# RWKV-7 chunk solver in a hybrid diffusion layer: picking products for the diagonal rows, one scatter per lane, and the keys' first product on VectorE

### What does this kernel compute?

```
def step(S, inp):
    rt, wt, kt, vt, kkt, at = inp
    sa = jnp.einsum('rbhvk,rbhk->rbhv', S, -kkt)
    S = S * wt[..., None, :] + sa[..., None] * (kkt * at)[..., None, :] + vt[..., None] * kt[..., None, :]
    return S, jnp.einsum('rbhvk,rbhk->rbhv', S, rt)
...
k_dir = k[:, :, None, :] * (1 + (a - 1) * k_a)
```

### What was edited?

Three things. First, the expansion of D is gone. TensorE picks row t of every block straight from D, with one product of 128x128 by 48 columns per row; `pick`, eight 128x128 matrices, is made once by a GpSimd copy out of the identity. Seven picks per lane replace one product of 384 columns. In passes over a far round with two lanes, the second lane's picks stand behind the state's product; in the pass over round 0 VectorE solves before it updates the state. Second, the scatter is one instruction of 128 partitions per lane, into ZM; TensorE turns it (12 products) and moves it unturned to the other half of the partitions (12 more), and ScalarE copies both banks in one instruction. Third, the keys' first product moves from GpSimd to VectorE, behind the scatter, and the bonus on GpSimd waits for it. The tables lose `same_block`.

```
-    def spread_pe(pe, n):
+    def spread_pe(pe, n, which):
+        if 0 in which:
+            before(pe, "grown", n)
+        if n == 0:
+            pe.wait_ge(picks_set, 1)
+        for d in which:
+            done(pe, "diagonal", n, d + 1)
+            right = C.D[:, d, :, :].rearrange("p b u -> p (b u)")
+            for t in range(BLOCK - 1):
+                row = BLOCK - 1 - t if d else t
+                mm = nc.tensor.matmul(S.PS[3 + 2 * d][:, t * DIAG_W:(t + 1) * DIAG_W], C.pick[:, row, :], right, start=True, stop=True)
+            mm.then_inc(f["spread"].sem, 1)
...
         if n is not None:
-            spread_pe(pe, n)
+            behind = [1] if r is not None and not is_near(r) and lanes(n) == 2 else []
+            spread_pe(pe, n, [d for d in range(lanes(n)) if d not in behind])
         if r is not None:
             state_pe(pe, r, 0)
+        if n is not None:
+            spread_pe(pe, n, behind)
...
+            for c in range(2):
+                for p in range(NP):
+                    for h in range(2):
+                        x = rows_of(h)
+                        run.append(turned_by(C.ZM[x, d, p, c, :], x, S.PS[2 + 2 * d][x, side(c, p)]))
+                        run.append(one(S.PS[3 + 2 * d][rows_of(1 - h), side(c, p)], ident[x, x], C.ZM[x, d, p, c, :]))
...
     def first_act(act, n, d):
         done(act, "t_turned", n, d + 1)
-        nc.scalar.copy(C.TW[:, d, 0, :, :, :].rearrange("p q c n -> p (q c n)"), bank(2 + 2 * d)).then_inc(f["first"].sem, 1)
+        nc.scalar.copy(C.TW[:, d, :, :, :, :].rearrange("p a c q n -> p a (c q n)"),
+                       S.PSALL[:, 2 + 2 * d:4 + 2 * d, 0:2 * HW]).then_inc(f["first"].sem, 1)
...
+    def k_dir_dve(dve, n, d):
+        done(dve, "ka", n, d + 1)
+        k = C.KT[:, d, :, :]
+        nc.vector.tensor_tensor(k, k, S.CZ[:, 0:3, tokens_at(n, d)], ALU.mult).then_inc(f["k_dir"].sem, 1)
...
-        link(dve, nc.vector.tensor_reduce(out, kept.rearrange("p b (q u) -> p b u q", u=BLOCK), AX.X, ALU.add))
-        shape = [P, 2 * NP, BLOCK, BLOCK]
-        nc.vector.tensor_tensor(C.rows[:, d, :, :, :], C.D[:, d, :, :].unsqueeze(2).to_broadcast(shape),
-                                C.place[:, d, :].unsqueeze(1).unsqueeze(3).to_broadcast(shape), ALU.mult).then_inc(f["expanded"].sem, 1)
+        nc.vector.tensor_reduce(out, kept.rearrange("p b (q u) -> p b u q", u=BLOCK), AX.X, ALU.add).then_inc(f["diagonal"].sem, 1)
...
-        for h in range(2):
-            x = rows_of(h)
-            shape = [N, 2 * NP, N // BLOCK, BLOCK]
...
+        shape = [P, 2 * NP, N // BLOCK, BLOCK]
+        inv = C.X[:, d, :, ::-1] if d else C.X[:, d, :, :]
+        nc.vector.tensor_tensor(C.ZM[:, d, :, :, :].rearrange("p c k (q u) -> p (c k) q u", u=BLOCK), inv.unsqueeze(2).to_broadcast(shape),
+                                C.in_block.unsqueeze(1).to_broadcast(shape), ALU.mult).then_inc(f["scattered"].sem, 1)
...
+        solve_first = r is not None and n is not None and is_near(r)
+        if r is not None and not solve_first:
             state_dve(dve, r, 0)
         if n is not None:
             solve_dve(dve, n)
+            if solve_first:
+                state_dve(dve, r, 0)
             for d in range(lanes(n)):
                 scatter_dve(dve, n, d)
+            for d in range(lanes(n)):
+                k_dir_dve(dve, n, d)
...
-        done(pool, "ka", r, 2)
+        done(pool, "k_dir", r, 2)
...
-            for d in range(lanes(n)):
-                done(pool, "ka", n, d + 1)
-                k = C.KT[:, d, :, :]
-                nc.gpsimd.tensor_tensor(k, k, S.CZ[:, 0:3, tokens_at(n, d)], ALU.mult).then_inc(f["k_dir"].sem, 1)
...
+            nc.gpsimd.tensor_copy(C.pick.rearrange("p s (q v) -> p s q v", v=BLOCK),
+                                  ident.rearrange("p (q s) -> p s q", s=BLOCK).unsqueeze(3).to_broadcast([P, BLOCK, P // BLOCK, BLOCK]),
+                                  ).then_inc(picks_set, 1)
```

More of the change, by code:

```diff
@@ L100 @@
     "state_b": (P, 2, NP, W2), "state_b_next": (P, OTHERS, NP, W2), "state_c": (P, 2, NP, N), "state_c_next": (P, OTHERS, NP, N),
-    "c_mask": (P, 2, LEVELS + 3, N), "c_ident": (P, N), "c_block": (P, N + 2 * BLOCK + P),
+    "c_mask": (P, 2, LEVELS + 3, N), "c_ident": (P, N), "c_block": (P, N + 2 * BLOCK),
 }
@@ L1548, in __init__ @@
         self.AKRK = [area.cut(2, 2, NP, 2, N) for area in (X, near)]
+        self.pick = near.cut(BLOCK, P)
         self.ARR = [X.cut(2, 2, NP, P) for _ in range(2)]
@@ L1559, in __init__ @@
         self.mask, self.id64 = X.cut(2, LEVELS + 3, N), X.cut(N)
-        self.block = X.cut(N + 2 * BLOCK + P)
+        self.block = X.cut(N + 2 * BLOCK)
         self.in_block, self.place = fold(self.block[:, 0:N], N // BLOCK, BLOCK), fold(self.block[:, N:N + 2 * BLOCK], 2, BLOCK)
-        self.same_block = self.block[:, N + 2 * BLOCK:]
         self.D, self.X, self.part = (rs.cut(2, 2 * NP, BLOCK) for _ in range(3))
-        self.rows = Z.cut(2, 2 * NP, BLOCK, BLOCK)
         self.reset = rs.cut(2 * NP * CPAD)
@@ L1577, in recur_c @@
     scaled_by = dict(decay_arg=1, tanh=1, sw=1, summed=1, ep=1, exped=1, ends=1, a_em=1, b_rows=1, a_rows=1, ka=1, k_dir=1,
-                     k_rows=1, gram_l=1, masked_l=1, unit_l=1, expanded=1, spread=1, scattered=1, t_turned=1, first=1, lt=LEVELS,
+                     k_rows=1, gram_l=1, masked_l=1, unit_l=1, diagonal=1, spread=1, scattered=1, t_turned=1, first=1, lt=LEVELS,
                      zm=LEVELS, tz=LEVELS, grown=LEVELS, turned=3, copied=3, v_moved=1)
@@ L1597, in recur_c @@
     n_bonus, n_tiles, n_solved = [0], [0], [0]
+    DIAG_W = 2 * NP * BLOCK
     ident = S.const("ident")
@@ L1815, in turned_by @@
         return one(out, src, ident[rows, rows])
-    def spread_pe(pe, n):
-        before(pe, "grown", n)
-        for d in range(lanes(n)):
-            done(pe, "expanded", n, d + 1)
-            nc.tensor.matmul(S.PS[3 + 2 * d][:, 0:2 * HW], C.same_block, C.rows[:, d, :, :, :].rearrange("p b s u -> p (b s u)"),
-                             start=True, stop=True).then_inc(f["spread"].sem, 1)
+    def spread_pe(pe, n, which):
[10 more added lines that the diff above has]
+            mm.then_inc(f["spread"].sem, 1)
     def beside_pe(pe, n, items, a):
@@ L1915, in round_pe @@
             done(pe, "scattered", n, d + 1)
-            run = [turned_by(C.TW[rows_of(1 - h), d, 1, p, c, :], rows_of(1 - h), S.PS[2 + 2 * d][rows_of(h), side(c, p)])
-                   for c in range(2) for p in range(NP) for h in range(2)]
+            run = []
+            for c in range(2):
[4 more added lines that the diff above has]
+                        run.append(one(S.PS[3 + 2 * d][rows_of(1 - h), side(c, p)], ident[x, x], C.ZM[x, d, p, c, :]))
             run[-1] = (run[-1][0], "t_turned")
@@ L2153, in solve_dve @@
         done(dve, "x_set", n, 1)
-        rows = S.PSALL[:, 3:2 + 2 * m:2, 0:2 * HW].rearrange("p d (b s u) -> p d b s u", s=BLOCK, u=BLOCK)
+        rows = S.PSALL[:, 3:2 + 2 * m:2, 0:(BLOCK - 1) * DIAG_W].rearrange("p d (s b u) -> p d s b u", s=BLOCK - 1, u=BLOCK)
         for t in range(BLOCK - 1):
@@ L2158, in solve_dve @@
             here = C.X[:, 0:m, :, t:t + 1].to_broadcast([P, m, 2 * NP, BLOCK - 1 - t])
-            link(dve, nc.vector.tensor_tensor(part, rows[:, :, :, t, later], here, ALU.mult))
+            link(dve, nc.vector.tensor_tensor(part, rows[:, :, t, :, later], here, ALU.mult))
             link(dve, nc.vector.tensor_tensor(x, x, part, ALU.add))
     def scatter_dve(dve, n, d):
-        for h in range(2):
-            x = rows_of(h)
-            shape = [N, 2 * NP, N // BLOCK, BLOCK]
[L2167 to L2171, removed]
+        shape = [P, 2 * NP, N // BLOCK, BLOCK]
+        inv = C.X[:, d, :, ::-1] if d else C.X[:, d, :, :]
+        nc.vector.tensor_tensor(C.ZM[:, d, :, :, :].rearrange("p c k (q u) -> p (c k) q u", u=BLOCK), inv.unsqueeze(2).to_broadcast(shape),
+                                C.in_block.unsqueeze(1).to_broadcast(shape), ALU.mult).then_inc(f["scattered"].sem, 1)
     def beside_dve(dve, n, items):
@@ L2726 @@
     shared["c_block"] = arr(_np.concatenate([row % N // BLOCK == _np.arange(N) // BLOCK, row % BLOCK == _np.arange(BLOCK),
-                                             BLOCK - 1 - row % BLOCK == _np.arange(BLOCK), row // BLOCK == _np.arange(P) // BLOCK],
+                                             BLOCK - 1 - row % BLOCK == _np.arange(BLOCK)],
                                             1).astype(f32))
```

3 lines of the change are left out of this document (1 added, 2 removed).

### What did one profiled run look like?

How to read it: one execution, slowest core, us unless ns; L and a number is a source line. 1 busy time by engine, 2 the same in 40 slices (tenths; PEclk the granted TensorE clock), 3 DMA queues, 4 the chain that set the end, 5 groups by cost and what they waited for, 6 DMA issues and landing times. The chain is left out here.

```text
span 833.6 us, 19223 instructions; the slowest of 8 cores (815.3 to 833.6 us)
## 1 busy us (share of the span) xinstructions
PE 704.4 (85%) x8553; PEld 630.0 (76%) x8553; DVE 403.4 (48%) x844; ACT 262.8 (32%) x550; POOL 104.7 (13%) x99
## 2 busy tenths in 40 slices
PE   1788999999999968998368787777768798999996
PEld 0268999999999944565257686766658688999996
DVE  2178600799544347445575677665584533111001
ACT  2176423622413043631225254534333211110000
POOL 0100104222422003100040204011060000000000
PEclk9679999999999988868559897988869989999999
DMA  8964011211210137554100000000000299875800
GB/s 267 331 203 152 1 37 65 76 51 51 76 51 26 26 114 244 212 207 166 61 10 3 2 14 2 4 3 3 2 2 4 84 328 381 285 267 200 298 6 29
DMA packets 18290, 90.59 MB, mean 109 GB/s; under 512 B 1824, under 2 KB 4128, under 8 KB 13856
## 3 DMA queue, kind: packets, MB, share of 16 engines
q1 hardware_dynamic: 18144, 89.36, 31.5%
q0 software_dynamic: 64, 0.00, 0.0%
HBM read 88.17 MB, written 1.19 MB: 107 GB/s over the span
## 5 line engine op out<-in xcount | busy, mean ns | idle before, releaser
L1658 PE MATMUL banks<-early 64*64 64x64 f32 (+2 forms) x1824 | 75.2, 237 | 20.4 <-DVE early L2079 6.3
L1658 PEld LDWEIGHTS banks<-early 64*64 64x64 f32 (+2 forms) x1824 | 66.1, 149 | 30.9 <-issue 9.5
L465 PE MATMUL banks<-h_high_r,w_high_r 128*128 128x390 f32 (+1 forms) x400 | 77.4, 333 | 2.9 <-ACT h_high_r L537 2.6
L465 PE MATMUL banks<-h_high_r,w_low_r 128*128 128x390 f32 (+1 forms) x400 | 74.3, 328 | 0.0
L465 PE MATMUL banks<-h_low_r,w_high_r 128*128 128x390 f32 (+1 forms) x400 | 73.9, 327 | 0.0
L401 POOL TENSOR_TENSOR w_low_r<-early,w_high_r 128x1024 fp32r<-128x1024 f32 x19 | 46.0, 2427 | 213.0 <-ACT w_high_r L521 213.0
L465 PEld LDWEIGHTS banks<-h_high_r,w_high_r 128*128 128x128 f32 x400 | 68.0, 192 | 5.3 <-issue 2.9
L465 PEld LDWEIGHTS banks<-h_high_r,w_low_r 128*128 128x128 f32 x400 | 67.5, 192 | 0.0
L465 PEld LDWEIGHTS banks<-h_low_r,w_high_r 128*128 128x128 f32 x400 | 67.0, 192 | 0.3 <-DVE h_low_r L724 0.3
L2481 PE MATMUL banks<-early 128*128 128x144 f32 x448 | 59.9, 298 | 3.2 <-DVE early L2643 2.9
L2481 PEld LDWEIGHTS banks<-early 128*128 128x128 f32 x448 | 58.6, 199 | 4.2 <-issue 3.1
(11 more groups left out here) (318 smaller groups left out, 1227.0 us busy)
## 6 DMA issues: line engine op xcount, KB each, us to landing
early<-in_w SPq DMA_DIRECT2D x23, 1024.0 KB, 6.3
early<-in_w_mod SPq DMA_DIRECT2D x10, 1536.0 KB, 7.9
early<-in_w_in SPq DMA_DIRECT2D x29, 512.0 KB, 3.9
mlstm_columns<-in_w SPq DMA_DIRECT2D x9, 1024.0 KB, 6.4
early<-in_x SPq DMA_DIRECT2D x3, 1560.0 KB, 39.6
rwkv_columns<-in_w_mod_first SPq DMA_DIRECT2D x2, 2048.0 KB, 19.7
early<-in_w_mod_first SPq DMA_DIRECT2D x2, 2048.0 KB, 31.4
early<-in_w_out SPq DMA_DIRECT2D x4, 1024.0 KB, 13.0
```

Source lines behind the costliest of these rows:

```text
L465: mm = nc.tensor.matmul(bank[:, 0:width], w[:, slot, k, :], x[:, g, k, 0:width], start=(q == 0 and k == 0), stop=(q == 2 and k == KB - 1))
L1658: return (lambda: nc.tensor.matmul(out, left, right, start=start, stop=stop)), flag
```

### How fast was the old version?

| | |
|---|---|
| median of 3 runs | 833.08 us (830.54 to 834.5) |
| the profiled execution, its own time | 835.4 us |
| its span, slowest core (core 3) | 833.6 us |
| PE busy | 704.4 us (85%) |
| DVE busy | 403.4 us (48%) |
| ACT busy | 262.8 us (32%) |
| POOL busy | 104.7 us (13%) |
| mean granted TensorE clock, core 3 | 0.892 |

### What happened to the run time?

Run time stayed within half a per cent, down by 0.42%.

The kernel after took 829.47 us (median of 20 runs, 825.8 to 883.9), the kernel before 832.66 us on the same chips: a ratio of 0.9958 with a 95% interval of 0.994 to 0.9976. That is 0.42% or 3.5 us faster, less than the 0.5% (4.2 us) that the prediction took as what a measurement of this kernel tells from no change, though the interval leaves out 1; the forecast was 5.8 us. The profiled execution took 832.69 us with a span of 830.7. Four of the 20 executions of the kernel after ran in a slower state, at a lower clock on the cores of one die (838.67 to 883.93 us); medians here are over all executions, while every ratio leaves such ones out and is the figure to compare by.

The account below looks back on a forecast made before the run. The recurrence stage (252 of 833.6 us) was taken as bound by short cross-engine waits and a clock falling in them; turns 1.4 + 1.0 + 2.6 + 2.2 - 0.2 - 1.2 = 5.8 us saved, 833.1 to 827.3 us, range 818 to 835.

Parts of the forecast that it names:

- The intervals between picks: TensorE's picking products: 0.11 us start to start at 2.4 GHz, 0.21 at 1.2, so 1.7 or 3.2 us a lane.
- I take the clock to fall and return where it does now.: In turn 3: first lane's picks fast, second's slow (544.7 to 547.9), so the solve starts 1.2 us earlier.
- Turn 1: Pass solving round 1's chunk matrices: solve beside the state's 96 products, which end at about 470.6 instead of 473.0; 2.2 us saved.
- Turn 0: Pass solving round 0's chunk matrices: lower clock throughout, slow picks end 0.9 later, wide copy ahead of tanh; 1.2 us lost.
- Turn 4: Pass solving round 4, one lane: picks end 0.2 to 0.5 us later, scatter and keys cancel; 0.2 us lost.
- the clock comes back later: Rival, chance 0.10: thin picks delay the upper clock's return, 1.9 us in each of five two-lane turns; 837 to 844 us.
- Turn 3: Pass solving round 3: solve 1.2 us earlier, scatter 1.2 gained, keys' product 1.0 back; 1.4 us saved.
- the fast rival: Rival, chance 0.18: no TensorE pause between lanes, so picks run fast and the clock stays up; 14 us saved, 819.
- Turns 2 (1.3 against 1.0) and 5 (2.0 against 2.6): Passes solving rounds 2 and 5: 1.0 us saved in the first, 2.6 in the second, with second picks slow or partly fast.
- Step 1: Sign in the profile after: TensorE's idle before the picks falls from 20.4 to about 10 us, none ahead of a second lane.
- The keys' product, 1.0 us back in every turn,: Keys' first product on VectorE delays the second and the state's second half by 1.0 us, cancelling most of the scatter's gain.
- Picks fast, clock stays up: Rival, chance 0.18: clock stays up through both lanes' picks; 14 us saved over the turns, 819 us.

Follow-up runs that it names:

- e2: The changed kernel with each picking product streaming its 48 columns three times (144 columns); 815.43 us, ratio 0.9805 to the kernel before.
- e9: The kernel before with seven products that compute nothing ahead of each spread, where TensorE waits for the expansion; 821.42 us, ratio 0.9889.
- e3: The kernel before with only the single scatter per lane and the keys' product on VectorE, keeping old expansion, spread and order; 826.26 us, ratio 0.9959.
- e5: The changed kernel with the old expansion and spread in place of the picks; scatter, keys' product and new order stay; 824.36 us, ratio 0.9926.
- e6: The changed kernel with the keys' first product back on GpSimd and the bonus waiting as before; 829.22 us, ratio 0.9954 to the kernel before.
- e12: e2 with the keys' first product back on GpSimd; 816.31 us, ratio 0.9827 to the kernel before.
- e4: The kernel before with only the picks and the new order, keeping half-width scatters and the keys' product on GpSimd; 826.65 us, ratio 0.9948.

### Why the prediction came out as it did

Direction and range held; the size did not (3.5 against 5.8 us saved), and the terms by turns missed in both directions. That the sum still came near is in part luck: turns 0, 1, 4 and 5 together came out 5.7 us worse than forecast and turns 2 and 3 2.6 us better.

**What held.** The intervals between picks (0.11 and 0.21 us, from two-column products) gave 1.7 and 3.2 us a lane, and 1.73 and 3.22 were measured. The prediction weighed a rule of the Trainium skill here, "TensorE: Matmul & The Clock Gate", section "LDWEIGHTS (loading the stationary operand)", by which a weight load takes its columns over 1.2 GHz, an estimated 107 ns for 128, with no term for the clock. This trace doesn't agree for these fp32 products at the lower clock: there fourteen instructions took 3.22 us, some 0.23 each, against 1.73 or 0.12 at the upper. The rows were the better guide. The scatter (1.05 forecast, 1.03 measured) and the wide copy held too:

```profile
437.63 0.80 ACT L2007 COPY early<-banks 128x768 f32<-128x768 f32 x1 [4.54 <-PE banks L1658]
```

The picks' table, forecast at about 3 us, took 1.04; it was hidden either way.

**The step that failed: "I take the clock to fall and return where it does now."** It stands behind four terms, and the runs showed in its place that the clock hung on what TensorE streams: with three copies of the same columns (e2), or with products that compute nothing in the waits (e9), it stayed up where it fell here.
- *Turn 1, 2.2 us forecast, none measured (+0.3).* The term supposed the state's 96 products to run partly at the upper clock again. They took 5.13 us on the slowest core, and 4.7 in the median of the cores against 4.6 before. The picks of 48 columns did not keep the clock up: with three times the columns the same products take 3.06 (e2). This term is the largest miss, 2.5 us; turns 0 and 4 add 2.6 and turn 3 gives 2.3 back.
- *Turn 0, 1.2 lost forecast, 2.9 measured.* The forecast took "the lower clock throughout" from core 3, which needs 16.4 us to the turning back. In the change seven of eight cores need 17.1 to 17.3: the 0.9 later that was worked out. But the earlier trace rows already has core 5 with 14.5 at 0.63, and five of the eight cores did that before; only one wins the clock there now. This isn't the picks' doing alone: in e3 and e5, which have the spread, seven of eight cores also stay at the lower clock and turn back at some 15.7 (0.7 ahead of core 3 before, as the keys' product no longer stretches the second expansion), and the turn is 2.0 and 1.8 longer than before. Whether one of the parts that they share with the change does this or the one execution of each is chance isn't settled.
- *Turn 4, 0.2 lost forecast, 1.1 measured.* On two of the eight cores, 2 and 5, the clock stays down for some 20 us of this turn, and on core 5 the turn takes 36.3 us. That is the rival "the clock comes back later", in one turn instead of the three from which it would have decided. The picks aren't needed for it either: e5, with the one spread in their place, has 20 us and more at the lower clock in this turn on three cores, and e3 on one. Core 5 of the change and core 3 of e5:

```profile
578.60:599.00 20.40, 17.82 (x314) 16.31 (x314) 8.18 (x27) 6.55 (x17) 0.00 (x0) 0.50 0.01 2
```

```profile
566.01:586.06 20.05, 17.47 (x293) 14.98 (x295) 7.61 (x26) 6.53 (x17) 0.00 (x0) 0.50 0.01 2
```

- *Turn 3, 1.4 saved forecast, 3.7 measured.* Here it erred the other way: the second picks were fast (1.76 us) on four of the eight cores, core 5 among them, with no pause between the lanes, the case of the fast rival. Turns 2 (1.3 against 1.0) and 5 (2.0 against 2.6) came out about as worked out, with second picks of 3.0 to 3.2 us on every core.

**The idle time.** Step 1 expected it to fall from 20.4 to about 10 us, none of it ahead of a second lane; it fell to 6.8, none ahead of a second lane. More of the wait was removed than forecast, but much of the time went into products at the lower clock.

**The keys' product, 1.0 us back in every turn,** was the mis-sized term of the sum: e6 and e12 show no difference. What hides it isn't settled; it may be that TensorE has turns and level products to do meanwhile, so that the state's second half, which waits for the keys, doesn't set its pace. Without this term the forecast would have been higher still, so more than the missing 2.3 us has to be put down to the other terms.

**The rivals.** "Picks fast, clock stays up" was given 14 us, with 3.4, 3.2, 3.3 and 4.3 us saved in turns 1, 2, 3 and 5. The change does not do this, but e2 comes near, by streaming three times the columns: up to the turning back its medians go from 23.3 to 20.3, 17.0 to 13.5, 16.2 to 13.2 and 17.5 to 13.4 (3.0, 3.5, 3.0, 4.1), over the whole turns they are 2.1, 3.3, 3.5 and 2.9 shorter, and 16 us are saved in all (0.9805 of 831.47; by the mean of the stage in the profiled executions 12.9). So the price of the clock was about right. What decides it was left open: the prediction named the pause of 2.1 us between the lanes and the thinness of the new stream, and took the clock of the kernel before without weighing one against the other. The pause matters, as e9 shows by filling it; but taking it away is worth little where what fills it streams 48 columns per weight load, as turn 2 of the change shows: there the second lane takes 3.0 to 3.2 us on every core.

**Open.** Why turn 3 keeps the clock on core 5 and three others and turn 2 doesn't, though neither has a pause between its lanes and TensorE idles 0.90 us ahead of turn 2's picks and 1.21 ahead of turn 3's, isn't settled; nor is why turn 4 differs between cores (36.3 us on core 5, 30.9 in the median) and why turn 0 wins the clock back on most cores before and on few in the change, e3 and e5. How the 3.5 us split between scatter, order and picks isn't either: e3, e4, e5 and the change all lie within 0.9926 to 0.9959 with overlapping intervals.

### What carries over to other kernels?

A wait that was removed from TensorE's queue was worth here what the clock made of the time: look at the granted clock in the stretches behind it before booking the gain, and price each product at both clocks. Where a chain of small products sets the pace, test the clock by itself, with products that compute nothing in the waits or with more columns per weight; if that alone speeds the kernel up, as it did here by 1.1% (e9 against the kernel before) and 1.5% (e2 against the change), the clock and not the instruction count is the thing to work on. An operation that was moved to another engine should be moved back once in an experiment, alone: it may turn out to be worth nothing in either place.

### What did the runs show of the hardware that I had not expected?

- Columns were nearly free behind a new fp32 weight of 128 columns: fourteen instructions take 1.73 us with 48 columns and 1.95 us with 144, both at the upper clock (2.4 GHz). At the lower one (1.2 GHz) the same fourteen of 48 columns take 3.22.
- TensorE was busy for all of 6.18 us in turn 0's picks, with the clock at 0.50 throughout; the same stretch of e2, with 144 columns for 48, was granted 0.61 and took 5.96.
- Work that computes nothing brought more than twice the change's gain: e9 adds 14 recorded instructions to each lane's wait and ends 8.4 us earlier than the kernel before (821.42 against 829.78).
- GpSimd's copy of 1,024 elements per partition took 1.04 us, as long as one of its products of 384 elements (2.10 us for two).
